# A hybrid retention and Fourier layer on 8 cores: one instruction list for the first head, wide w_in rows, finer PSUM banks, a later gate row

## The edit

The host lays w_in out by partition, so that a load reads one long row in each. The first head of entry 0 follows one list, FRONT, for all engines, in place of three tables woven together; its first eviction is shared four and four between ScalarE and VectorE (two and six before), and the centring of head 1 stands in the list. The gate row's VectorE part (GG) comes two steps after its matmuls (GT). G of the mixing stage uses four banks in place of two where they are free, and E is copied by VectorE instead of ScalarE. In the first output stage the transposed input goes to two banks for two tiles (four banks for four tiles before) and is evicted 256 wide, all by VectorE.

```diff
@@ -91,6 +91,14 @@
     return np.concatenate(cols)
 
+def win_rows(w_in):
+
+
+    w = w_in[:, head_columns()].reshape(8, 128, 3072).transpose(1, 0, 2)
+    parts = [w[:, :, 0:1024]] + [w[:, :, 1024 + 512 * h:1536 + 512 * h] for h in range(4)]
+    return np.ascontiguousarray(np.concatenate([p.reshape(128, -1) for p in parts], axis=1))
+
+
...
@@ -163,7 +171,7 @@
         self.small_d = din("c_small", [128, 588])
         self.bgate_d = din("b_gate", [D])
         self.gpost_d = din("g_post", [D])
-        self.win_d = din("w_in", [D, 3 * D])
+        self.win_d = din("w_in", [128, 8 * 3 * D])
         self.wf_d = din("w_f", [4, 128, 128])
         self.wout_d = din("w_out", [D, D])
         self.cd = {k: din(k, v) for k, v in CONST_SHAPES.items()}
@@ -308,7 +316,7 @@
 
 
-ACT_EV = (0, 1)
+ACT_EV = {0: (0, 1, 2, 3), 1: (0, 1), 2: (0, 1), 3: (0, 1), 4: (0, 1)}
 
 GROUP_OF_X = [0, 1, 2, 4]
@@ -419,17 +427,18 @@
 def pool_program(q, s, M):
     e, dma = q.e, q.e.dma_start
     wada_v = M.wada_d.rearrange("(k p) c -> p k c", p=128)
-    win_v = M.win_d.rearrange("(k p) c -> p k c", p=128)
+    winf_v = M.win_d[:, 0:8192].rearrange("p (k c) -> p k c", k=8)
+    winr_v = M.win_d[:, 8192:24576].rearrange("p (h k c) -> p h k c", h=4, k=8)
 
     def load_head(b, h):
-        dma(out=M.WINR[h], in_=win_v[:, :, 1024 + 512 * h:1536 + 512 * h]).then_inc(s.up("winr%d" % h, b, by=16), 16)
+        dma(out=M.WINR[h], in_=winr_v[:, h, :, :]).then_inc(s.up("winr%d" % h, b, by=16), 16)
 
     dma(out=M.ident, in_=M.cd["c_ident"]).then_inc(s.up("ident", by=16), 16)
     for k in range(8):
         dma(out=M.WADA[:, k, :], in_=wada_v[:, k, 0:2048]).then_inc(s.up("wada%d" % k, by=16), 16)
     for half in range(2):
         part = slice(4 * half, 4 * half + 4)
-        dma(out=M.WINR[0][:, part, :], in_=win_v[:, part, 1024:1536]).then_inc(s.up("winr0" + "ab"[half], by=16), 16)
+        dma(out=M.WINR[0][:, part, :], in_=winr_v[:, 0, part, :]).then_inc(s.up("winr0" + "ab"[half], by=16), 16)
 
     e.memset(M.mhalf, -0.5).then_inc(s.up("mhalf"), 1)
     q.wait_ge(("mhalf",))
@@ -441,7 +450,7 @@
             dma(out=M.R1, in_=M.cd["c_R1"].rearrange("p (r c) -> p r c", r=16)).then_inc(s.up("r1", by=16), 16)
         if b == 0 and (h, sd, p) == (2, 0, 0):
             q.wait_ge(("ggp", 1))
-            dma(out=M.WINF, in_=win_v[:, :, 0:1024]).then_inc(s.up("winf", by=16), 16)
+            dma(out=M.WINF, in_=winf_v).then_inc(s.up("winf", by=16), 16)
 
     for b in range(NB):
         def start(h):
@@ -564,11 +573,12 @@
 
         def G(g, n):
             q.wait_ge(("Y", b, g, 3), ("YE", b), ("AB", 3))
-            q.wait_ge(bank.take(n % 2, "G", b, g, n))
+            z = ps[g_bank(b, g, n)][:, :]
+            q.wait_ge(bank.take(g_bank(b, g, n), "G", b, g, n))
             q0, mir = 8 * (G_PARTS[n] % 2), G_PARTS[n] // 2
-            e.matmul(ps[n % 2][:, :], M.ABm[:, g, 0, :], M.Yt[g][:, 0, q0:q0 + 8, mir:mir + 64],
+            e.matmul(z, M.ABm[:, g, 0, :], M.Yt[g][:, 0, q0:q0 + 8, mir:mir + 64],
                      start=True, stop=False)
-            e.matmul(ps[n % 2][:, :], M.ABm[:, g, 1 + mir, :], M.Yt[g][:, 1, q0:q0 + 8, mir:mir + 64],
+            e.matmul(z, M.ABm[:, g, 1 + mir, :], M.Yt[g][:, 1, q0:q0 + 8, mir:mir + 64],
                      start=False, stop=True).then_inc(s.up("Gp", b, g, n), 1)
 
         fourier_order(b, fgate=lambda k: fgate(b, k, 2 + k % 2), E=E, S2=S2, G=G)
@@ -580,7 +590,7 @@
                 q.wait_ge(("ident",))
             if t == 0:
                 for k in range(4):
-                    q.wait_ge(bank.take(4 + k, "h0" if 2 * k + 1 in ACT_EV else "h1", g, 2 * k + 1))
+                    q.wait_ge(bank.take(4 + k, "h0" if 2 * k + 1 in ACT_EV[g] else "h1", g, 2 * k + 1))
             q.wait_ge(("xn0", u))
             for ic in range(8):
                 ins = e.transpose(out=psb[4 + ic // 2][:, ic % 2 * 512 + t * 128:ic % 2 * 512 + t * 128 + 128],
@@ -588,7 +598,7 @@
             ins.then_inc(s.up("xT0", u), 1)
 
         def CP(h):
-            q.wait_ge(("cen", 0, h), ("h0", CTX_GROUP, 1), ("h1", CTX_GROUP, 7))
+            q.wait_ge(("cen", 0, h), ("h0", CTX_GROUP, ACT_EV[CTX_GROUP][-1]), ("h1", CTX_GROUP, 7))
             for bb in range(NB):
                 k = RING[0, "CP", h, bb]
                 q.wait_ge(bank.take(k, "cv", h))
@@ -653,9 +663,9 @@
 
         def P(h, t):
             if b:
-                q.wait_ge(("hT", t // 4, 5), ("hTa", t // 4, 7), ("cen", 1 if h >= 2 else 0, h))
+                q.wait_ge(("hT", t // 2, 7), ("cen", 1 if h >= 2 else 0, h))
             else:
-                q.wait_ge(("h0", GROUP_OF_X[t // 4], 1), ("h1", GROUP_OF_X[t // 4], 7))
+                q.wait_ge(("h0", GROUP_OF_X[t // 4], ACT_EV[GROUP_OF_X[t // 4]][-1]), ("h1", GROUP_OF_X[t // 4], 7))
                 q.wait_ge(("cen", 0, h) if h or t else ("cena",))
             k = MAIN[b, "P", h, t]
             q.wait_ge(bank.take(k, "qkv", b, h, t))
@@ -745,9 +755,10 @@
         def XT(t):
             q.wait_ge(("xn", t))
             for ic in range(8):
-                if t % 4 == 0 and ic % 2 == 0:
-                    q.wait_ge(bank.take(4 + ic // 2, "hTa" if ic + 1 in NEXT_ON_ACT else "hT", t // 4, ic + 1))
-                ins = e.transpose(out=psb[4 + ic // 2][:, ic % 2 * 512 + t % 4 * 128:ic % 2 * 512 + t % 4 * 128 + 128],
+                k, c0 = 4 + t // 2 % 2 * 2 + ic // 4, ic % 4 * 256 + t % 2 * 128
+                if t % 2 == 0 and ic % 4 == 0:
+                    q.wait_ge(bank.take(k, "hT", t // 2, ic + 3))
+                ins = e.transpose(out=psb[k][:, c0:c0 + 128],
                                   in_=M.xn[t % 2][:, ic * 128:(ic + 1) * 128], identity=M.ident)
             ins.then_inc(s.up("xT1", t), 1)
 
@@ -782,28 +793,29 @@
 
 
...
+FRONT = [("SQ", 0), ("SQ", 1), ("RS", 0), ("SCL", 0), ("XT", 0), ("SQ", 2), ("SCL", 1), ("XT", 1), ("TAB",),
+         ("SQ", 3), ("RS", 1), ("SCL", 2), ("XT", 2), ("SCL", 3), ("XT", 3), ("ADA",), ("EV", 0), ("SQ", 4),
+         ("SQ", 5), ("RS", 2), ("CENTRE0",), ("SQ", 6), ("SQ", 7), ("RS", 3), ("SCL", 4), ("P", 0, 0), ("SCL", 5),
+         ("SCL", 6), ("P", 0, 1), ("SCL", 7), ("XT", 4), ("SQ", 8), ("P", 0, 2), ("SQ", 9), ("RS", 4), ("XT", 5),
+         ("XT", 6), ("XT", 7), ("EV", 1), ("RG", 0, 0), ("SCL", 8), ("SQ", 10), ("SCL", 9), ("P", 0, 3), ("SQ", 11),
+         ("P", 0, 4), ("P", 0, 5), ("SQ", 12), ("P", 0, 6), ("SQ", 13), ("XT", 8), ("XT", 9), ("RS", 5),
+         ("SCL", 10), ("SCL", 11), ("XT", 10), ("XT", 11), ("EV", 2), ("R", 0, 0), ("RS", 6), ("SCL", 12),
+         ("P", 0, 7), ("R", 0, 1), ("SQ", 14), ("RG", 0, 1), ("SQ", 15), ("RS", 7), ("P", 0, 8), ("SQ", 16),
+         ("X", 0, 0), ("QD", 0, 0), ("SCL", 13), ("SCL", 14), ("SCL", 15), ("SQ", 17), ("P", 0, 9), ("SQ", 18),
+         ("X", 0, 1), ("RS", 8), ("XT", 12), ("SCL", 16), ("SQ", 19), ("XT", 13), ("SCL", 17), ("QD", 0, 1),
+         ("XT", 14), ("P", 0, 10), ("XT", 15), ("EV", 3), ("RG", 0, 2), ("P", 0, 11), ("XT", 16), ("XT", 17),
+         ("RS", 9), ("SCL", 18), ("SCL", 19), ("R", 0, 2), ("XT", 18), ("XT", 19), ("EV", 4), ("CP", 0), ("CK", 0),
+         ("CEN", 1), ("CENB", 1), ("CV", 0), ("P", 0, 12), ("P", 0, 13), ("S0", 0), ("KV", 0, 0, 0),
+         ("ST", 0, 0, 0), ("X", 0, 2), ("KV", 0, 0, 1), ("ST", 0, 0, 1), ("P", 0, 14), ("P", 0, 15), ("R", 0, 3),
+         ("SC", 0, 0), ("PT", 0, 0), ("KV", 0, 0, 2), ("SC", 0, 1), ("PT", 0, 1), ("ST", 0, 0, 2), ("RG", 0, 3),
+         ("QD", 0, 2), ("X", 0, 3)]
+
 
 CONTEXT = {7: [("CP",)], 8: [("CK",)], 9: [("CV",)], 10: [("S0",)]}
 
-CENTRES = {(0, 0, 16): 1, (0, 1, 14): 2, (0, 2, 14): 3, (1, 0, 15): 2, (1, 1, 15): 3}
-CENTRED = {(0, 0, 18): 1, (0, 1, 17): 2, (0, 2, 17): 3, (1, 0, 17): 2, (1, 1, 17): 3}
+CENTRES = {(0, 1, 14): 2, (0, 2, 14): 3, (1, 0, 15): 2, (1, 1, 15): 3}
+CENTRED = {(0, 1, 17): 2, (0, 2, 17): 3, (1, 0, 17): 2, (1, 1, 17): 3}
 GATES = {(1, n, i): 3 * n + j for n in range(4) for j, i in enumerate((1, 10, 13))}
 
@@ -858,15 +870,13 @@
         if name in parts:
             parts[name](*args)
 
-    if b == 0:
-        for part in NORM_FIRST:
-            do(*part)
     for n in range(5):
+        if (b, n) == (0, 0):
+            for part in FRONT:
+                do(*part)
+            continue
         for i in range(20):
-            if (b, n) == (0, 0):
-                name, k = HEAD0[i]
-                do(name, 0, k)
-            elif n < 4 and i < 16:
+            if n < 4 and i < 16:
                 do("P", n, i)
             elif n < 4:
                 do("RG", n, i - 16)
@@ -876,7 +886,7 @@
                 for part in LATE.get(i, ()):
                     do(part[0], n - 1, *part[1:])
             if n < 4:
-                for part in (EARLY if b or n else EARLY0).get(i, ()):
+                for part in EARLY.get(i, ()):
                     do(part[0], n, *part[1:])
             for part, table in (("CEN", CENTRES), ("CENB", CENTRED)):
                 if (b, n, i) in table:
@@ -884,15 +894,12 @@
```

(68 more changed lines are left out.)

## The program it belongs to

```python
# D_MODEL 1024, BATCH 16, SEQ 2048, CTX_LEN 256, 4 Fourier groups and 4 retention heads of 128
shift, scale, gate = adaln_params(c, w_ada, b_ada)          # silu(c) @ w_ada + b_ada
h_c = modulate(rms_norm(ctx, g_pre), shift_c, scale_c)
... k, v of h_c @ w_in give the final context states st_fwd, st_bwd
h = modulate(rms_norm(x, g_pre), shift, scale)
f_in, f_gate, q, k, v, r_gate = jnp.split(h @ w_in, IN_SPLITS, axis=-1)
q, k = axial_rotary(q) * QK_SCALE, axial_rotary(k)
ret, _, _ = bidirectional_retention(q, k, v, decay_logit, st_fwd, st_bwd)   # chunks of 128
y = jnp.concatenate([fourier_branch(f_in, f_gate, w_fourier),               # fft2, product, silu gate
                     gated_retention(ret, r_gate, ret_gn_gain)], axis=-1) @ w_out
return x + gate * rms_norm(y, g_post)
```

## Baseline

| | us |
|---|---|
| median of 3 runs (lowest to highest) | 697.53 (697.42 to 697.65) |
| the profiled execution, its own time | 698.03 |
| its span, slowest core | 696.5 (cores: 689.6 to 696.5) |
| TensorE busy in the span | 599.0 (86%) |
| VectorE busy | 402.0 (58%) |
| ScalarE busy | 362.9 (52%) |
| granted TensorE clock, mean by core | 0.981 to 0.989 of full speed |

### Profiler output for the unedited kernel

One profiled execution on the slowest core, in us unless ns is written; L12 is line 12 of the kernel. 1 busy time (PEld: TensorE's weight loads), 2 busy tenths in 40 slices (PEclk: granted clock), 3 DMA queues, 4 the chain that ended last, 5 costly groups with the idle time before them and its releaser, 6 DMA issues.

```text
span 696.5 us, 13851 instructions; the slowest of 8 cores (689.6 to 696.5 us)
## 1 busy us (share of the span) xinstructions
PE 599.0 (86%) x4272; PEld 357.0 (51%) x4272; DVE 402.0 (58%) x780; ACT 362.9 (52%) x876; POOL 166.8 (24%) x401
## 2 busy tenths in 40 slices
PE   0317768898989999989999999999999999989994
PEld 0304445665745756645444445565665656543441
DVE  3034557777657674413466655668676763433776
ACT  5106843565535565454577655566464755452332
POOL 4002222533323334400011121142433425200000
PEclk9999979999989999999999999999999999999998
DMA  8999259997044522870199999000400005740993
GB/s 190 169 247 295 71 64 144 173 182 93 1 56 67 122 62 47 163 196 20 62 199 210 186 149 134 1 1 2 123 1 1 2 1 92 147 127 1 297 302 156
DMA packets 30659, 79.38 MB, mean 114 GB/s; under 512 B 3318, under 2 KB 13814, under 8 KB 30460
## 3 DMA queue, kind: packets, MB, share of 16 engines
q0 software_dynamic: 15488, 28.88, 28.6%
q1 hardware_dynamic: 15100, 49.62, 25.4%
HBM read 77.99 MB, written 25.17 MB: 148 GB/s over the span
## 4 chain that ended last, share of the span: by engine, by line
PE 70%; DVE 10%; DMA 8%; issue 5%; ACT 4%; POOL 2%; DVEq 0%; ACTq 0%; POOLq 0%
PE ps L665 17%; PE ps L741 15%; PE ps L541 8%; PE ps L645 8%; DMA R<-w_in 6%; PE ps L673 6%; DVE R L1155 4%; ACT R L966 4%; DVE R L1163 4%; PE ps L597 2%; PE ps L683 2%; DMA R<-c_sin 2%; PE ps L693 2%; PE ps L712 1%; PE ps L560 1%
## 5 line engine op out<-in xcount | busy, mean ns | idle before, releaser
L966 ACT ACTIVATE R<-ps 128x128 bf16<-128x128 f32 (+5 forms) x494 | 247.6, 538 | 281.6 <-PE ps L665 107.5
L665 PE MATMUL ps<-R 128*128 128x384 bf16 x1024 | 188.4, 332 | 16.5 <-DVE R L1155 11.8
L665 PEld LDWEIGHTS ps<-R 128*128 128x128 bf16 x1024 | 98.0, 99 | 79.6 <-issue 24.6
L1155 DVE TENSOR_TENSOR R<-R 128x1024 bf16<-128x1024 bf16 (+3 forms) x187 | 115.7, 655 | 20.2 <-ACT R L966 11.6
L1155 DVE TENSOR_TENSOR R<-ps,R 128x512 bf16<-128x512 f32 (+2 forms) x114 | 72.2, 650 | 86.0 <-PE ps L571 46.7
L741 PE MATMUL ps<-R 128*128 128x512 bf16 x512 | 113.3, 379 | 2.6 <-DVE R L1163 2.2
L1163 DVE SCALAR_TENSOR_TENSOR R<-R,ps 128x128 f32<-128x128 f32 x240 | 83.0, 346 | 56.0 <-PE ps L693 26.0
L498 POOL CAST R<-R 128x128 bf16<-128x128 f32 x240 | 72.7, 307 | 158.6 <-DVE R L1163 158.4
L966 ACT ACTIVATE R<-R 128x512 bf16<-128x512 bf16 (+7 forms) x162 | 96.1, 631 | 12.7 <-DMA R<-x 6.5
L741 PEld LDWEIGHTS ps<-R 128*128 128x128 bf16 x512 | 49.3, 98 | 60.3 <-issue 4.0
L1163 DVE SCALAR_TENSOR_TENSOR R<-ps,R 128x512 bf16<-128x512 bf16 (+1 forms) x64 | 64.9, 1014 | 9.8 <-PE ps L722 6.6
(11 more groups left out here) (73 smaller groups left out, 501.3 us busy)
## 6 DMA issues: line engine op xcount, KB each, us to landing
R<-x SPq DMA_DIRECT2D x48, 512.0 KB, 8.7
out<-R POOLq DMA_DIRECT2D x16, 512.0 KB, 11.4
out<-R SPq DMA_DIRECT2D x16, 512.0 KB, 5.3
R<-w_in POOLq DMA_DIRECT2D x5, 1024.0 KB, 17.6
R<-w_ada POOLq DMA_DIRECT2D x8, 512.0 KB, 23.5
R<-R SPq DMA_DIRECT2D x64, 64.0 KB
R<-w_out POOLq DMA_DIRECT2D x16, 256.0 KB, 6.8
R<-ctx SPq DMA_DIRECT2D x4, 512.0 KB, 18.6
```

The costliest lines, as they stand in the source:

```text
L665: ins = e.matmul(ps[k][:, 0:384], M.hT[:, ic, t * 128:(t + 1) * 128], W(ic, 1024 + h * 512, 1408 + h * 512), start=ic == 0, stop=ic == 7)
L966: return e.activation(out=out, in_=in_, func=func, **kw)
L1155: return e.tensor_tensor(out=out, in0=in0, in1=in1, op=op)
```

## A guess before measuring

TensorE was taken to bound most of the kernel, but to wait for w_in until 50.6 us and run the first head with holes. Terms: -11 - 1 - 3 - 3 + 1 + 2 = -15 us, giving 682.5 us, range 672 to 692.

## Measured

Run time went down by 3.9%.

| | before | after |
|---|---|---|
| median, us | 697.59 (697.42 to 698.47, 4 runs) | 671.06 (666.37 to 672.78, 4 runs) |
| ratio after to before | | 0.9607 (95% interval 0.9552 to 0.9661) |
| spans of the cores in the profiled execution, us | 689.6 to 696.5 | 659.4 to 671.2 |
| TensorE / VectorE / ScalarE busy, slowest core, us | 599.0 / 402.0 / 362.9 | 595.2 / 410.5 / 357.5 |

Every gain in us that stands beside a ratio further down is worked out from that ratio and the time of the kernel before that ran beside it; medians can differ from it by up to 1 us.

A forecast was written before the change was run, and what follows sets the result against it.

The forecast's parts named there:

- the give-back to loads: Front of the kernel, where it is bound by loads: 2 us more counted as given back.
- The hole of 16.7 us: First head: longest wait of the transposes for VectorE's scaling; about 11 us of it expected back.
- the clock would rise: First head, 90 to 105 us: filling the hole lifts the granted clock from 0.73; counted within the 11 us.
- c_sin as the reason: First head: c_sin load, 12.41 us on the chain, held up VectorE's rotation and the scalings and evictions behind it.
- the rotation's place: First head: scalings up to group 2 and its eviction go ahead of the first rotation; part of the 11 us.
- Wider w_in rows, 1 us: Front: wider rows shorten the w_in load that ends at 50.6 us by about 1 us.
- The gate row, 3 us: Stage at 195 to 210 us: gate row's VectorE part two steps later gives 3 us back.
- Mixing and output, 3 us less 1 us: Mixing and first output stages: finer banks give perhaps 3 us over both batches; VectorE's added evictions give 1 back.

The follow-up runs named there:

- the constants first: Kernel after with the small constant loads (c_M, c_CS, w_f) issued ahead of the w_ada gate columns and head 2's w_in: 666.72 us, ratio to before 0.9551.

## Looking back

### Why the prediction was right in its direction and too small

The forecast was 15 us and the measured gain 26.5 us, 0.9 us beyond the range. The main cause is the first head, whose work follows one list for all engines instead of three tables woven together. With this list alone, its first eviction shared four and four and the Silu table loaded earlier, the kernel took 682.97 us against 697.8 us, a ratio of 0.9775 (0.9746 to 0.9805); by the ratios that is 15.7 of 27.4 us. TensorE reached the context product of head 0 (keys and values of the context) at 86.0 us instead of 102.9 us. Two steps of the prediction failed: it looked for the time of the first head in a hole and in a load that did not hold the head up, and it sized the gain in mixing and output from one slice of each. A third, the give-back to loads, it had too small and in the wrong place. The errors had opposite signs, so it is luck that the time came out as near the range as it did: the quickest core ended at 659.4 us.

The change is an order, not less work. TensorE's busy time went only from 599.0 to 595.2 us, and the clock accounts for as much: for the same 264 matmuls from the first projection to the context product it was busy 37.4 us at a granted clock of 0.91 before and 33.6 us at 1.00 after (medians of the cores).

**The hole of 16.7 us: wrong place.** The prediction took the longest wait of the transposes for VectorE's scaling as a hole in the head and took 11 us of it. The list of waits that it read covered 0 to 130 us, and this wait stood before 50 us, under the load of w_ada, ahead of the first projection at 46.2 us. After the change the transposes still waited 27.0 us for the scaling, against 28.5 us before. The term was right only in its region, and too small: 16.9 us were won between the first projection and the context product, of which 3.8 us are less busy time at the higher clock. That the clock would rise when the head's holes closed, from 0.73 in 90 to 105 us, was right: the same stage has 1.00 after.

**c_sin as the reason: wrong, the rotation's place: partly right.** The chain of waits showed 12.41 us of c_sin, and the prediction read that as time for which VectorE stood still. VectorE's own waits show 1.2 us for it. A load on the chain only says that its landing came last; how long anyone waited is told by the waits of the engine. Moving the squares forward, as told next, made VectorE wait longer for c_sin, 2.1 us, and the kernel was faster all the same. Two things had held the head up instead. ScalarE took the squares of tiles 4 to 7 behind the copies of the first projections, after 11.55 us of idling, and VectorE's scalings waited 17.8 us for the roots that GpSimd makes of them (12.4 us with the squares moved): moving the squares forward alone gave 4.8 us (ratio 0.9931, 0.9912 to 0.9950). And the first rotation, with the transpose of its result, stood ahead of the work that the next group's projections need: moving it back alone gave 6.6 us (0.9906, 0.9890 to 0.9922). Both together gave 9.1 us (0.9870, 0.9855 to 0.9884) and brought the context product forward by 10.0 us, nearly the sum of 4.7 and 5.8 us. About 7 us of the list's 16.9 remain with the rest of it. Some 2 of these 7 us are the clock: with both moves TensorE was busy 35.4 us in this stretch at 0.94, with all of the change 33.6 us at 1.00 (medians of the cores). Which entries of the list, or its shared first eviction or earlier Silu table, carry the rest stays open.

**Wider w_in rows, 1 us: about right, on thin evidence.** The second half of head 0's w_in landed 39.8 us after its issue instead of 41.5 us (medians of the cores; 41.5 us too with the list alone, which has the narrow rows), though the software queue's packets went from 15488 to 9344. The context product started 0.8 us earlier than with the list alone. The first projection doesn't tell the two apart: 46.2 us before, 45.2 us with the list alone, 45.5 us with all of the change. The page "DMA: Bandwidth & Descriptors" of the Trainium skill, section "Specifications", puts the smallest transfer for full rate at 512 bytes. The w_in rows were 2 KB in memory already, so by that page little was to be won, and the trace agrees: 1.7 us of 41.5.

**The gate row, 3 us: about right.** From the products AB to the last context product TensorE took 81.1 us before, 79.6 us with the list alone and 76.8 us after, so 2.8 us belong to what the list doesn't have, and the gate row's later VectorE part is what acts there: the transposes' wait of 3.1 us for VectorE, on every core before and with the list alone, is gone on every core after. No run changed the gate row alone.

**Mixing and output, 3 us less 1 us: mis-sized, it was 9.5 us.** The idle time was read from one slice of 15 us in each stage. Over the whole first output stage (339 to 406 us) TensorE had been busy 62.85 of 67 us, and 4.4 us were won there: the stage went from 67.3 to 62.9 us, with 62.44 us busy in 63 on the quickest core. TensorE had waited 2.2 us for VectorE ahead of output products and 1.9 us ahead of the transposes of the next entry's input; after, 0.5 us and nothing. No run took this stage's change alone. The mixing stages gave 1.2 and 3.9 us. With two banks in place of four for the products G these stages took 78.4 and 60.7 us instead of 77.8 and 57.4 us, so the banks carry 3.9 of the 5.1 us; TensorE had waited for VectorE to empty a bank five times in the second stage, 0.3 to 0.6 us each and 2.4 us in all. The larger share is in the second entry, where all four groups of products now have four banks; in the first entry only the last group has them. The prediction charged 1 us for the evictions moved to VectorE. Its busy time in the output stage rose from 43.0 us to 52.3 us, but that left it 10.7 of 63 us to spare, and TensorE's waits for it became shorter.

**2 us given back to loads in the front: not there, and a dearer give-back was not foreseen.** The small load of w_f (128 KB) was issued behind 2048 KB of w_ada and 1024 KB of w_in in GpSimd's queue. Before it landed in 22.7 us and was wanted 26 us later. After, it was issued at 87.3 us and took 51.1 us on core 1, while from 104.6 us SyncE's copies of x ran beside it, and four cores waited 1.4 to 7.3 us for it. Issued ahead of the large loads it landed in 4.7 us and nobody waited. By the page "DMA: Bandwidth & Descriptors" of the Trainium skill, section "Queues, rings and completion order", each DMA engine takes turns between queues packet by packet; that fits a load slowed by copies on another queue, though no run here took the copies away. The copies can't be all of it: on cores 0, 2, 4 and 6 they began at the same time, and the load landed in 24.6 to 29.1 us. This wait (5.1 us) and a late x load (3.9 us) make up 9.0 of the 11.8 us that lie between the slowest and the quickest core, and the low clock behind the wait adds to them; so the slowest core gained 25.3 us where a core without them gained about 35 us.

Put together: 16.9 (list), 0.7 (ahead of the first projection), 4.3 (with the gate row), 5.1 (mixing), 4.4 (output), and up to 4 between the context product and AB, less about 9 us on the slowest core. The 4 us, for which the prediction had no term, come with the list too: 51.5 us before, 47.7 us with the list alone on the cores that wait for nothing new there. TensorE's busy time for that stretch fell from 46.0 to 43.7 us, as the granted clock rose from 0.96 to 1.00.

### What to carry to other kernels

Read waits in a window that begins where the stage begins: a hole in a load phase looks like a hole in the stage behind it. In an engine that works in order, look for what stands ahead of the entry that feeds the bottleneck, and move that entry; a load on the chain of waits is a reason only when the engine's own waits give it the time. And when a stage is moved forward, check each load that it needs by its landing time, small ones behind large ones first: slack of 26 us was enough before and missing after.

### What the runs showed of the hardware

- A load of 128 KB took 22.7, 51.1 and 4.7 us to land on the same core number, by its place in the queue and what ran beside it. In one execution of the kernel after it took 24.6 to 29.1 us on cores 0, 2, 4 and 6 and 50.3 to 52.5 us on cores 1, 3, 5 and 7, with the same loads and copies on each. Why is open.
- Wide rows cut the software queue's packets by 40%, and the second half of head 0's w_in landed in 39.8 us instead of 41.5 us.
- TensorE's granted clock was 0.77 in the stretch from 135 to 150 us on core 7. It fell in the course of the idle of 5.1 us: 1.00 in 134 to 136 us, 0.59 in 136 to 138 us, then 0.50, which is the lower of its two levels (1.2 of 2.4 GHz), in 138 to 142 us. It was back at 1.00 from 144 us on.
- A higher granted clock took 3.8 us off the busy time of the same 264 matmuls: 37.4 us at 0.91, 33.6 us at 1.00.
- In every kernel with the list of the first head that was traced, TensorE stood still on one or two cores at about 130 us, for 1.4 to 4.4 us, and waited for nothing that the profile shows. With the constants first it was 4.4 us on core 0 and 1.4 us on core 3, in the kernel after 3.0 us on core 1 and 1.4 us on core 5. The hole always lies between the first and the second of the eight matmuls of a projection, where the program has no wait. The cause stays open.
